# Full 128-row tiles, scores three ahead, and the row sums of the prompt softmax on VectorE

## The diff under test

It puts full 128-row tiles where narrower ones stood: the rotated score products take 128 rows, with zeros in the upper 64 of one side; the gates' product takes 128 rows in place of 17; the query's rotated and swapped columns lie side by side in the weights, so that one 128-column product makes both, and one multiplication on VectorE both parts; a head's causal block of the gated attention is one product in place of two. The scores run three sets ahead, through four banks and five buffers; the transposes of the samples then have one bank in place of two. The ones product of each set is gone: VectorE adds each set's exponentials into an f32 tile, at the end of the unit splits the sum into two bf16 tiles, and TensorE multiplies both with ones, two products per unit, after the third set of the next unit.

```diff
@@ -572,7 +577,7 @@
                 if s:
                     e.wait_ge(s_eb, s)
                 e.wait_ge(s_kgT, s // 4 + 1)
-                e.matmul(PS[3][0:T, :], lhsT=kgT[64:81, s * 128:s * 128 + T], rhs=WGA[64:81, :], start=True, stop=True,
+                e.matmul(PS[3][0:T, :], lhsT=kgT[:, s * 128:s * 128 + T], rhs=WGA, start=True, stop=True,
                          skip_group_check=True).then_inc(s_gate, 1)
 
             def cumsum(s):
@@ -618,9 +623,7 @@
                         i = e.matmul(PS[5][0:64, h * 64:(h + 1) * 64], lhsT=kT, rhs=qT, start=h == 0, stop=True,
                                      skip_group_check=True)
                         continue
-                    c = h * 128
-                    e.matmul(PS[5][:, c + 64:c + 128], lhsT=kT, rhs=qT[:, 64:128], start=h == 0, stop=True, skip_group_check=True)
-                    i = e.matmul(PS[5][0:64, c:c + 64], lhsT=kT[:, 0:64], rhs=qT[:, 0:64], start=False, stop=True,
+                    i = e.matmul(PS[5][:, h * 128:(h + 1) * 128], lhsT=kT, rhs=qT, start=h == 0, stop=True,
                                  skip_group_check=True)
                 i.then_inc(s_A, 1)
...
@@ -1083,18 +1088,14 @@
                 t0, N = OG[gi]
                 ring_wait(e, ("n", n))
                 for c in range(4):
-                    i = e.matmul(pbank(("n", n))[:, 0:N], lhsT=WUQ[:, c, h * 192:h * 192 + 128], rhs=c_qnT[:, c, t0:t0 + N],
+                    i = e.matmul(pbank(("n", n))[:, 0:N], lhsT=WUQ[:, c, h * 256:h * 256 + 128], rhs=c_qnT[:, c, t0:t0 + N],
                                  start=c == 0, stop=c == 3, skip_group_check=True)
                 i.then_inc(s_p, 1)
                 if n >= 2:
                     e.wait_ge(s_qr, n - 1)
-                px, pxr = PS[4 + n % 2 * 2][0:64, 0:N], PS[5 + n % 2 * 2][0:64, 0:N]
                 for c in range(4):
-                    e.matmul(px, lhsT=WUQ[:, c, h * 192 + 128:h * 192 + 192], rhs=c_qnT[:, c, t0:t0 + N], start=c == 0,
-                             stop=c == 3, skip_group_check=True)
-                for c in range(4):
-                    i = e.matmul(pxr, lhsT=WUQ[:, c, 1536 + h * 64:1600 + h * 64], rhs=c_qnT[:, c, t0:t0 + N], start=c == 0,
-                                 stop=c == 3, skip_group_check=True)
+                    i = e.matmul(PS[4 + n % 2 * 2][:, 0:N], lhsT=WUQ[:, c, h * 256 + 128:h * 256 + 256], rhs=c_qnT[:, c, t0:t0 + N],
+                                 start=c == 0, stop=c == 3, skip_group_check=True)
                 i.then_inc(s_px, 1)
 
...
+                ta = ta_r[n % 2]
                 if n >= 2:
                     e.wait_ge(s_qr, n - 1)
-                dve_step(e.tensor_tensor(out=ta[0:64, 0:N], in0=px, in1=ROPQ[0:64, 0, t0:t0 + N], op=ALU.mult))
-                k = dve_step(e.tensor_tensor(out=tb[0:64, 0:N], in0=pxr, in1=ROPQ[0:64, 1, t0:t0 + N], op=ALU.mult))
+                k = dve_step(e.tensor_tensor(out=ta[:, 0:N], in0=PS[4 + n % 2 * 2][:, 0:N], in1=ROPQ[:, t0:t0 + N], op=ALU.mult))
                 e.wait_ge(d_self, k)
-                e.tensor_tensor(out=q_ropeT[0:64, h, t0:t0 + N], in0=ta[0:64, 0:N], in1=tb[0:64, 0:N],
+                e.tensor_tensor(out=q_ropeT[0:64, h, t0:t0 + N], in0=ta[0:64, 0:N], in1=ta[64:128, 0:N],
                                 op=ALU.add).then_inc(s_qr, 1)
...
@@ -1164,7 +1163,9 @@
         krT_r = [A.at(D_RING - 1024, (512,), BF16), A.at(q_end, (512,), BF16)]
         A.top = D_RING + 14 * 4096
         krT_r.append(A.alloc((512,), BF16))
-        P_r = A.ring(4, (512,), BF16)
+        P_r = A.ring(4, (512,), BF16) + [WGA]
+        racc_r = [A.at(lnv_at + i * 2048, (512,), F32) for i in range(2)]
+        rhi, rlo = (A.at(sst_at + 2048 + i * 1024, (512,), BF16) for i in range(2))
         rl = A.alloc((512,), F32)
         onf = A.at(sst_at, (512,), F32)
...
@@ -1198,11 +1201,11 @@
         chunk_of = lambda g: 8 * (g // 9) + g % 9 - 1
         g_of = lambda c: 9 * (c // 8) + c % 8 + 1
         n_alpha = lambda g: g - g // 9
-        ring_use = [("ex", 0, k) for k in range(8)] + [("sc", 0), ("sc", 1)]
+        ring_use = [("ex", 0, k) for k in range(8)] + [("sc", 0), ("sc", 1), ("sc", 2)]
         tr_use = []
         for t, (a, s) in enumerate(SETS):
-            if t + 2 < NS:
-                ring_use.append(("sc", t + 2))
+            if t + 3 < NS:
+                ring_use.append(("sc", t + 3))
             if expand_after(a, s) is not None:
                 ring_use.append(("ex", a // 2 + 1, expand_after(a, s)))
...
@@ -1287,9 +1296,9 @@
                 ring_free(e, v)
                 e.wait_ge(s_exK, 4 * (h + 1))
                 ks = slice(s * 128, (s + 1) * 128)
-                e.matmul(PS[v % 3][:, lo:512], lhsT=K_r[h % 2][:, ks], rhs=q_nopeT[:, h, q_cols(a, s)], start=True, stop=False,
+                e.matmul(SC[v % 4][:, lo:512], lhsT=K_r[h % 2][:, ks], rhs=q_nopeT[:, h, q_cols(a, s)], start=True, stop=False,
                          skip_group_check=True)
-                e.matmul(PS[v % 3][:, lo:512], lhsT=kgT[0:64, ks], rhs=q_ropeT[0:64, h, q_cols(a, s)], start=False,
+                e.matmul(SC[v % 4][:, lo:512], lhsT=kgT[:, ks], rhs=q_ropeT[:, h, q_cols(a, s)], start=False,
                          stop=True, skip_group_check=True).then_inc(s_sc, 1)
 
             def pv(t):
@@ -1303,17 +1312,23 @@
                     e.wait_ge(s_exV, 4 * (h + 1))
                     if a:
                         e.wait_ge(s_ofr, a)
-                        e.wait_ge(s_sfr, a)
-                p = P_r[t % 4][:, lo:512]
-                e.matmul(PS[3][:, lo:512], lhsT=V_r[h % 2][:, s, :], rhs=p, start=s == 0, stop=last, skip_group_check=True)
-                e.matmul(PS[4][:, lo:512], lhsT=cbv("ones0") if s == 0 else ones, rhs=p, start=s == 0, stop=last, skip_group_check=True).then_inc(s_pv, 1)
+                p = P_r[t % 5][:, lo:512]
+                e.matmul(PS[3][:, lo:512], lhsT=V_r[h % 2][:, s, :], rhs=p, start=s == 0, stop=last,
+                         skip_group_check=True).then_inc(s_pv, 1)
+
+            def row_sum(a):
+                e.wait_ge(s_rac, n_split(a))
+                if a:
+                    e.wait_ge(s_sfr, a)
+                e.matmul(PS[4], lhsT=ones, rhs=rhi, start=True, stop=False, skip_group_check=True)
+                e.matmul(PS[4], lhsT=ones, rhs=rlo, start=False, stop=True, skip_group_check=True).then_inc(s_rsum, 1)
 
             def trans(key, outs, ins):
                 u = u_at[key]
-                if u >= 2:
-                    trans_ready(e, u - 2)
+                if u >= 1:
+                    trans_ready(e, u - 1)
                 for o, i_ in zip(outs, ins):
-                    i = e.transpose(out=PSB[5 + u % 2][0:o[0], o[1]:o[1] + 128], in_=i_, identity=ident(128))
+                    i = e.transpose(out=PSB[5][0:o[0], o[1]:o[1] + 128], in_=i_, identity=ident(128))
                 i.then_inc(s_T, 1)
 
...
                     else:
                         c = chunk_of(g)
                         e.wait_ge(s_cT[c % 3], 32 * (c // 3 + 1))
                         for k in range(4):
-                            e.matmul(PS[v % 3], lhsT=q_s[:, k, q, :], rhs=cT_r[c % 3][:, k, :], start=k == 0, stop=False,
+                            e.matmul(SC[v % 4], lhsT=q_s[:, k, q, :], rhs=cT_r[c % 3][:, k, :], start=k == 0, stop=False,
                                      skip_group_check=True)
-                        e.matmul(PS[v % 3], lhsT=q_m[0:64, q, :], rhs=krT_r[c % 3][0:64, :], start=False, stop=True,
+                        e.matmul(SC[v % 4], lhsT=q_m[:, q, :], rhs=krT_r[c % 3], start=False, stop=True,
                                  skip_group_check=True).then_inc(s_ssc, 1)
...
@@ -1390,24 +1405,29 @@
             i.then_inc(s_qlat, 1)
             e.wait_ge(s_wuk, 32)
             e.wait_ge(s_wuv, 32)
-            e.wait_ge(s_qm, 3)
+            e.wait_ge(s_qm, 5)
+            e.wait_ge(s_init, 8)
             for k in range(8):
                 expand(0, k)
-            scores(0)
-            scores(1)
+            for t in range(3):
+                scores(t)
             e.wait_ge(s_qs, 4)
+            e.wait_ge(s_init, 11)
             for t, (a, s) in enumerate(SETS):
-                if t + 2 < NS:
-                    scores(t + 2)
+                if t + 3 < NS:
+                    scores(t + 3)
                 pv(t)
+                if a and s == 2:
+                    row_sum(a - 1)
                 if expand_after(a, s) is not None:
                     expand(a // 2 + 1, expand_after(a, s))
                 if step_after(a, s) is not None:
                     sample_step(step_after(a, s))
+            row_sum(15)
 
         def trans_out(u):
             k = tr_use[u]
-            bank = PSB[5 + u % 2]
+            bank = PSB[5]
             if k[0] == "OT":
                 return oT, bank[:, 0:512].rearrange("p (a b) -> p a b", b=128)
             if k[1] % 9 == 0:
...
@@ -1423,13 +1443,14 @@
                 a, s = SETS[t]
```

(118 more changed lines are left out.)

6 lines of the change are left out of this document (1 added, 5 removed).

## What the kernel has to compute

```python
q_nope, q_rope = q[..., :NOPE_DIM], q[..., NOPE_DIM:]          # 128 and 64 per head, 8 heads
q_rope = apply_rope(q_rope, cos[:, None, :], sin[:, None, :])
...
s = einsum('bqhc,bkc->bhqk', q_lat, ckv) + einsum('bqhr,bkr->bhqk', q_rope, kr)
s = s.astype(float32) * MLA_SCALE
s = where(mask, s, -inf)                                        # block-causal, chunks of 64
p = softmax(s, axis=-1).astype(ckv.dtype)
o = einsum('bhqk,bkc->bqhc', p, ckv)
...
log_a = log_sigmoid((g_lr @ w_ga + b_ga).astype(float32)) / GATE_TAU
attn = einsum('bthd,btshd,bshd->bhts', qf, decay, kf)           # causal in a block of 128
```

## Baseline

| what | before |
|---|---|
| time, median of 3 | 2245.67 us (2242.57 to 2246.35) |
| the profiled execution: time, span of its slowest core | 2264.01 us, 2262.5 us |
| busy in the span: TensorE, VectorE, ScalarE | 94%, 27%, 27% |
| chain that ended last, by engine | PE 85%, DMA 8%, DVE 3%, ACT 2% |
| query projection: first product, first product of the attention stage | 537.47 us, 591.91 us |
| first product of the output projection | 935.14 us |
| from 590 to 946 us, busy: TensorE, VectorE, ScalarE | 333.88, 130.02, 175.16 us |
| ones products of the attention stage (L1309), 512 columns | 96, mean 392 ns |
| VectorE, 128x512 f32 from f32 with a bank (L1547) | 738 ns |
| gated attention, L622 at 415.45 us, L622 of the next head | 415.73 us |

### Its profile

How to read it: one execution, slowest core, us unless ns; L and a number is a source line. 1 busy time by engine, 2 the same in 40 slices (tenths; PEclk the granted TensorE clock), 3 DMA queues, 4 the chain that set the end, 5 groups by cost and what they waited for, 6 DMA issues and landing times.

```text
span 2262.5 us, 35574 instructions; the slowest of 8 cores (2222.5 to 2262.5 us)
## 1 busy us (share of the span) xinstructions
PE 2120.9 (94%) x13510; PEld 1022.5 (45%) x13510; DVE 614.9 (27%) x1437; ACT 610.1 (27%) x1238; POOL 169.2 (7%) x317
## 2 busy tenths in 40 slices
PE   4979999989999999998999999999999999996799
PEld 2644444444443344344454444444444444443244
DVE  2843333345443343213611011011010000004533
ACT  2633454222354554433311011011011111113211
POOL 2000000100011122000010000000000000001000
PEclk9989999999899998999999999999999999998888
DMA  9950011633376686939563444333303343337811
GB/s 169 175 118 11 10 20 20 113 104 56 61 121 104 113 136 99 172 59 229 170 117 70 75 75 75 71 66 69 57 10 56 74 77 70 60 68 165 205 56 60
DMA packets 76932, 205.61 MB, mean 91 GB/s; under 512 B 12879, under 2 KB 21600, under 8 KB 75744
## 3 DMA queue, kind: packets, MB, share of 16 engines
q0 software_dynamic: 45488, 155.33, 40.4%
q1 hardware_dynamic: 31280, 48.01, 6.7%
HBM read 333.30 MB, written 25.31 MB: 159 GB/s over the span
## 4 chain that ended last, share of the span: by engine, by line
PE 85%; DMA 8%; DVE 3%; ACT 2%; issue 2%; POOL 0%; SPq 0%; DVEq 0%; ACTq 0%; POOLq 0%
PE ps L1767 28%; PE ps L1786 14%; PE ps L566 9%; PE ps L1813 4%; PE ps L1741 4%; DMA arena<-h_dram 3%; PE ps L1073 3%; PE ps L1292 2%; PE ps L1308 2%; DMA arena<-x_t 2%; PE ps L332 2%; PE ps L1290 1%; PE ps L1365 1%; PE ps L1309 1%; PE ps L1274 1%
## 5 line engine op out<-in xcount | busy, mean ns | idle before, releaser
L1767 PE MATMUL ps<-arena 128*128 128x512 bf16 (+1 forms) x4224 | 649.8, 317 | 1.2 <-DVE arena L1944 1.2
L1767 PEld LDWEIGHTS ps<-arena 128*128 128x128 bf16 x4224 | 316.3, 98 | 333.3 <-issue 1.6
L1786 PE MATMUL ps<-arena 128*128 128x512 bf16 (+1 forms) x2112 | 329.7, 317 | 0.0
L1786 PEld LDWEIGHTS ps<-arena 128*128 128x128 bf16 x2112 | 157.3, 98 | 164.2 <-issue 0.2
L566 PE MATMUL ps<-arena 128*128 128x512 bf16 (+1 forms) x960 | 221.4, 386 | 5.2 <-ACT arena L761 3.9
L1953 DVE TENSOR_TENSOR arena<-arena,ps 128x512 bf16<-128x512 f32 (+1 forms) x132 | 66.5, 530 | 548.6 <-ACT arena L1876 548.1
L1876 ACT ACTIVATE arena<-ps 128x512 f32<-128x512 f32 (+1 forms) x132 | 62.5, 474 | 566.0 <-PE ps L1767 565.9
L1813 PE MATMUL ps<-arena 128*128 128x512 bf16 (+1 forms) x768 | 148.0, 355 | 15.9 <-DVE arena L1981 15.9
L1916 DVE SCALAR_TENSOR_TENSOR arena<-arena 128x512 f32<-128x512 f32 (+1 forms) x64 | 48.7, 778 | 392.6 <-ACT arena L1824 392.6
L566 PEld LDWEIGHTS ps<-arena 128*128 128x128 bf16 (+1 forms) x960 | 92.7, 100 | 117.6 <-issue 18.6
L1846 ACT COPY arena<-ps 128x512 f32<-128x512 f32 (+1 forms) x96 | 44.4, 462 | 346.8 <-PE ps L1786 273.1
(11 more groups left out here) (237 smaller groups left out, 1940.9 us busy)
## 6 DMA issues: line engine op xcount, KB each, us to landing
arena<-w_gu_t POOLq DMA_DIRECT2D x88, 512.0 KB, 7.0
arena<-c_ft POOLq DMA_DIRECT2D x32, 512.0 KB, 5.8
arena<-c_tok POOLq DMA_DIRECT2D x32, 512.0 KB, 8.8
arena<-w_down_t POOLq DMA_DIRECT2D x32, 512.0 KB, 6.4
arena<-x_t POOLq DMA_DIRECT2D x16, 512.0 KB, 45.0
arena<-w_out_t POOLq DMA_DIRECT2D x16, 512.0 KB, 20.4
arena<-w_pg_t POOLq DMA_DIRECT2D x16, 512.0 KB, 44.1
y_outT<-arena SPq DMA_DIRECT2D x32, 256.0 KB, 2.0
```

The costliest lines, as they stand in the source:

```text
L1767: i = e.matmul(ps, lhsT=slot(place[t])[:, k, :], rhs=fT[:, k, COL[c]], start=k == 0 and (x == 0 or c != "R"), stop=k == 15, skip_group_che ...
L1786: i = e.matmul(PS[ix % 5][:, 0:WID[c]], lhsT=slot(place[t])[:, k % 16, :], rhs=act[:, k, :], start=k == 0, stop=k == 43, skip_group_check= ...
```

## Forecast, written ahead of the run

TensorE was taken to bound the kernel where the change acts (94% of the span). Savings of 40 (attention stage), 17 (query projection) and 9 us (gated attention) sum to 66 us, giving 2180 us, range 2155 to 2208.

## On the chip

New time over old: 0.9932, so faster.

The kernel after the change takes 2229.39 us (median of 4 runs, 2227.16 to 2232.76) against 2245.53 us (median of 4): a ratio of 0.9932, 95% interval 0.9915 to 0.9949. That is 16 us less; 66 us less were forecast. The gain is clear of the noise, but at under 2% it counts as the same in the forecast's chances, and this had been given 0.03. (Ratios are of undisturbed runs alone, so they need not be the quotient of two medians; each median under Experiments also counts one slower run, which moves it by 1 us at most.)

What follows compares the result with a forecast made beforehand.

Steps and rivals of the forecast that it cites:

- 40 us less were forecast: Attention stage: TensorE gives up 67 us, but waits for VectorE in the short units, so about 40 us are saved.
- the price of the additions on VectorE: Attention stage: 192 additions at some 0.7 us for a full one, plus 16 splits, add 130 to 145 us to VectorE.
- in the short units: Attention stage: VectorE, needing about 270 us, takes over as bound there and TensorE waits; 40 of 67 us saved.
- The strongest way to be slower: Attention stage: in-order VectorE makes copies and maxima late, 3 us in each of 36 steps, about 2290 us; slower 0.05.
- 67 us were reckoned: Attention stage, TensorE: narrow tiles 36 and 6 us, ones products 32 us, less 7 us put back by two per unit.
- the narrow tiles' 36 us (prompt scores) and 6 us (cache scores): Attention stage: about 0.19 us per set into and out of the 64-row product, 36 us over 192 sets; cache 6 us.
- The query projection: Each of 16 units keeps 8 of 12 products, 1.77 us in place of 2.82 us, giving 17 us.
- the stretch with the gated attention: Gated attention: one product in place of two saves some 7 us over 32 pairs, gate rows 2 us.

## Afterwards

### Why the prediction was right in direction and wrong in size

The kernel got faster by 16 us, where 66 us were forecast. In the attention stage even the direction was wrong: 40 us less were forecast, 11.7 us more were measured. One step failed: the price of the additions on VectorE.

**The main cause of the outcome.** The change saves some 66 us in the attention stage on TensorE and loses 78 us there again, because TensorE must wait for VectorE, whose list in fixed order now holds the row sums. With all of VectorE's part of the row sums left out, the kernel took 2148.65 us and the stage 273.2 us; with it, 2229.39 and 351.1 us. With the row sums put back on TensorE and everything else of the change kept, it took 2176.93 us. That run's stage took 297.6 us, so measured from 273.2 us the row sums cost 24 us of the stage on TensorE and 78 us on VectorE.

**What the 78 us consist of**, on one core, from the two traces with and without VectorE's part: TensorE's products are the same (1873 and 1872 in the trace). Its idle time is 78.0 against 273.1 - 249.3 = 23.8 us, 54 us more. Its busy time for these products is 273.4 against 249.3 us, 24 us more. 54 and 24 us make the 78 us. Most of the 24 us is the granted clock, 0.92 against 0.98 in the mean: in a wait such as the one of 4.66 us ahead of a copy of 0.21 us it fell to 0.50, and four full products then took 1.91 in place of 1.03 us. TensorE was granted 0.50 for 58 us of the stage against 10 us, and worked in 47.5 and 8.8 us of them; about half of the difference, 19 us, is an estimate of what that cost. The other 5 us were not taken apart. That the idle time lowered the clock is read from such stretches and from the order of the runs (78, 55, 54, 43, 26 and 24 us idle at a mean clock of 0.92, 0.93, 0.93, 0.96, 0.97 and 0.98); no run changed the clock alone.

**The step that failed.** The prediction added VectorE's work over the whole stage, 130 us and 130 to 145 us more, found about 270 us against the 276 us left to TensorE, and allowed some 27 us of waiting "in the short units", those of 8 sets. The sum of work was not too low: it came to 241 us, 113 us more than before. The step from it to time was wrong. VectorE never filled over the stage; it was busy for 68% of it. But in the 71 us in which TensorE waited for it, it was at work for 62 us: copies that TensorE needed stood in line behind additions, first copies and splits, and the sum over the stage does not show such a line. The additions waited 32.8 us for exponentials, but only 1.1 us of that fell into TensorE's waits. By units, against the kernel without VectorE's part, TensorE idled 25 us more in the short units, near the 27 us allowed, and 29 us more in the long ones of 16 sets, for which the prediction had nothing. The clock was not in the sum at all.

Two runs show that the place in the list and the amount of work both count. With each addition moved behind the copies, the same work took 2198.96 us; with each addition cut to 64 columns in the old place, 2198.01 us; with both, 2178.18 us. Alone they take 31 and 33 us off the stage, together 51 us; the remaining 27 us went when the short additions, the first copies and the splits went too.

**What was named and given too little weight.** The strongest way to be slower was this very thing: copies and maxima late behind the additions, with 3 us in each of 36 sample steps, 108 us on top of the sum. A slower kernel was given a chance of 0.05, with no reason stated. It came at about half that price: the kernel took 49 us more than the forecast sum, not enough to make it slower than before.

**What was right.** TensorE's products of unlike tile sizes started 0.31 and 0.32 us apart before the change, equal ones 0.22 us; in the sets read after it every step is 0.21 or 0.22 us. With VectorE's part out, the stage fell from 339.4 to 273.2 us, 66 us, where 67 us were reckoned; with the ones products back it fell by 42 us, as the narrow tiles' 36 us (prompt scores) and 6 us (cache scores) said. The query projection gave 19 us (17 forecast), the stretch with the gated attention 9 us (9 forecast).

### What to carry to other kernels

Before work is moved to an engine that looks idle, list what that engine already does for the bounding one, and ask what each such result will stand behind at the moment when it is needed; neither a busy share of 27% nor a sum of work over the stage said anything about that. A wait of some us on TensorE cost more than itself here where the granted clock fell with it, so read the clock of the stretches next to the waits. And test a bundle in parts: here the change without the moved row sums was worth 69 us, four times the whole.

### What was unexpected of the hardware

In a standstill of 4.66 us TensorE's granted clock fell to 0.50 and stayed there for some 13 us, although TensorE worked for most of the later part of that stretch; over the stage the same products were busy for 24 us longer, of which an estimated 19 us go to the clock. And a narrow addition on VectorE was not cheap: 64 columns of f32 took 223 ns on average, 512 columns 691 ns, so an eighth of the width cost a third of the time.
